# Token gather in rounded and remainder halves, first gather ahead of the branch, last quad without a gather

## What was changed

Token rows are no longer scaled: they are kept as a rounded half and a remainder half in the fp32r type, and a gather is four fp32r matmuls for each 128 features and one for the samples' rows, which hold both halves. The norm factor is gathered per slot (`RSLOT`) and applied at the activation and at the product with up. The gather of the first quad stands ahead of the branch. The chain of the router is shortened, counts are fp32r, and weights of the slots are made after the slots. The last quad does not gather; its down pieces come in two column halves, and the output leaves in three parts. In the load queue, up of quad 2 goes ahead of down of quad 1.

```diff
# TensorE: a tile behind the projection instead of two, tokens in two halves
+            def turn_tokens(k):
...
+                pe.wait_ge(sem("x1_by_gain"), k + 1)
+                for part, x in (("high", X1H), ("low", X1L)):
+                    for t in range(2):
+                        mm = pe.matmul(psum[token_banks[part, t]][:, cols_], x[:, k % 2, P * t:P * (t + 1)], ident_r[:, :],
+                                       start=True, stop=True)
...
+                mm = pe.matmul(psum[2][0:40, cols_], X1H[:, k % 2, SEQ:T + 32], ident_r[:, :], start=True, stop=True)
...
+            for m in range(KT):
+                full(branch_half(opened(("out", m), m % 2), 32 + m, OUT_SPLIT, True, True,
+                                 None if m else "merged_low"), ("out", m))
+                last_use[("out", m // 2)] = ("out", m)
+                if m:
+                    route(m - 1)
+                    if m < KT - 1:
+                        turn_tokens(m - 1)
+            route(KT - 1)
+            turn_tokens(KT - 2)
+            turn_tokens(KT - 1)
...
+            def gather(n, silus=None):
+
+                pe.wait_ge(sem("slots_found"), n + 1)
+                for k in range(KT):
+                    o = psum[4 + k // 4][:, P * (k % 4):P * (k % 4 + 1)]
+                    c = slice(P * (k % 4), P * (k % 4 + 1))
+                    for i, (part, t) in enumerate(((0, 0), (0, 1), (1, 0), (1, 1))):
+                        pe.matmul(o, token_rows(part, t, k // 4)[:, c], one_r[:, P * t:P * (t + 1)],
+                                  start=(i == 0), stop=False)
+                    mm = pe.matmul(o, sample_rows(k)[0:40, :], one_r[0:40, 2 * P:3 * P], start=False, stop=True)
...
+            for b in range(1, 8):
+                pe.wait_ge(drained[b], uses[b])
+            gather(0)
...
-                    if rounds == 1:
-                        gather(n + 1)
+                    if rounds == 1 and not is_last(q):
+                        gather(n + 1, n + 1)
...
+                    down(0)
+                    if is_last(q):
+                        pe.wait_ge(sem("back_ready"), n + 1)
+                        back(0)
+                        pe.wait_ge(sem("last_half_in"), 16 * QUAD)
+                        down(1)
+                    else:
+                        down(1)
+                        pe.wait_ge(sem("back_ready"), n + 1)
+                        back(0)
+                    back(1)
# SyncE's queue
                 next_pieces("gate", 2, 0)
+                next_pieces("up", 2, 0)
+                next_pieces("down", 1, 1)
+                next_pieces("gate", 3, 1)
                 with sp.Fori(0, QUADS // 2 - 2) as it:
-                    for b in range(1, 3):
-                        q = it * 2 + b
-                        next_pieces("down", q, b % 2)
-                        next_pieces("up", q + 1, (b + 1) % 2)
-                        next_pieces("gate", q + 2, b % 2)
+                    for b in range(2):
+                        q = it * 2 + b + 2
+                        next_pieces("down", q, b)
+                        next_pieces("up", q + 1, 1 - b)
+                        next_pieces("gate", q + 2, b)
...
+                for first, end in ((0, 4), (4, 6), (6, KT)):
+                    sp.wait_ge(sem("tile_added"), 2 + KT * QUADS * rounds - (KT - end))
+                    sp.dma_start(outs["yT"][:, first:end, :], X1[:, first:end, :]).then_inc(sem("y_out"), 16)
# ScalarE, for each output tile
-                if m >= 4:
-                    act.wait_ge(sem("x1_tile_used"), m - 3)
-                a.activation(X1SQ[:, m % 4, :], X1[:, m, :], ACT.Square).then_inc(sem("x1_squared"), 1)
+                if m >= 2:
+                    wait_x1_tile(act, m - 2)
+                a.activation(X1SQ[:, m % 2, :], X1[:, m, :], ACT.Square).then_inc(sem("x1_squared"), 1)
+                a.activation(X1H[:, m % 2, 0:T], X1G[:, m % 2, :], ACT.Copy).then_inc(sem("x1_squared"), 1)
...
-                    a.activation(SG, psum[0][:, 0:D_FF], ACT.Silu).then_inc(sem("silu"), 1)
...
+                    a.activation(SG, psum[0][:, 0:D_FF], ACT.Silu, scale=RSLOT[buf if rounds == 1 else 0]
+                                 ).then_inc(sem("silu"), 1)
# VectorE, for each output tile, and the slots ahead of the branch
+                dve.wait_ge(sem("x1_squared"), 2 * m + 2)
+                low_part(v, X1L[:, m % 2, :], X1G[:, m % 2, 0:SEQ], X1H[:, m % 2, 0:SEQ])
+                low_part(v, X1H[:, m % 2, T + 24:T + 32], X1G[:, m % 2, SEQ:T], X1H[:, m % 2, SEQ:T]
+                         ).then_inc(sem("x1_by_gain"), 1)
...
+            find_slots(0, 0)
+            b = wait_filled(dve, "total")
+            drains(v.tensor_reduce(MX2[:, 0:1], b[:, 0:32], AX.X, ALU.max), "total")
+            wait_drained(dve, "total")
+            v.tensor_copy(worst[:, :], MX2[:, 0:1]).then_inc(sem("worst_ready"), 1)
...
+            weigh_slots(0, 0)
+            store_gathered(0)
```

More of the change, by code:

```diff
@@ L419, in branch_high, with token_rows, sample_rows @@
             return branch_highs[h % 4][:, :].rearrange("p (k n) -> p k n", n=P)
+        buffer_of = [CHUNK * (number["out", i] % WBUFS) for i in (1, 2, 3)]
+        HG = tiles("W", P, buffer_of[2], buffer_of[2] + 1024)
+        DOWNED = at("W", buffer_of[2] + 1024, buffer_of[2] + 2048)
+        def token_rows(part, t, half):
+            o = buffer_of[half] + 512 * (2 * part + t)
+            return w_low[:, o:o + 512]
+        def sample_rows(k, n=1):
+            return samples_a[:, P * k:P * (k + n)] if k < 6 else samples_b[:, P * (k - 6):P * (k - 6 + n)]
         place, uses, last_use = {}, [0] * 8, {}
@@ L436, in steps, with quad, is_last @@
         def steps(eng, rounds, body):
-            with eng.Fori(0, QUADS // 2) as it:
-                for b in range(2):
-                    q = it * 2 + b
-                    if rounds == 1:
[L442 to L445, removed]
+            def quad(b, q):
+                if rounds == 1:
+                    body(b, q, q)
+                else:
+                    with eng.Fori(0, rounds) as r:
+                        body(b, q, q * rounds + r)
+            with eng.Fori(0, QUADS // 2 - 1) as it:
+                for b in range(2):
+                    quad(b, it * 2 + b)
+            quad(0, QUADS - 2)
+            quad(1, QUADS - 1)
+        def is_last(q):
+            return isinstance(q, int) and q == QUADS - 1
         def wait_filled(eng, name):
@@ L912, in _ @@
             pe.wait_ge(sem("router_in"), 16)
[L913 to L921, removed]
+            token_banks = {("high", 0): 3, ("high", 1): 4, ("low", 0): 6, ("low", 1): 7, "samples": 2}
@@ L922, in _, with route @@
+            def route(k):
                 if k == 0:
                     opened("route", 5)
[L924 to L933, removed]
+                pe.wait_ge(sem("x1_made"), k + 1)
+                pe.wait_ge(sem("x1_squared"), 2 * k + 1)
@@ L951, in _ @@
-            pe.wait_ge(sem("chosen"), 1)
[L952 to L967, removed]
-            def experts(rounds):
[L970 to L979, removed]
+                if k == KT - 1:
+                    full(mm, "route")
@@ new lines, in turn_tokens @@
+            def turn_tokens(k):
+                half, cols_ = k // 4, slice(P * (k % 4), P * (k % 4 + 1))
+                if k % 4 == 0:
+                    for name, bank in token_banks.items():
+                        opened(("htok", name, half), bank)
+                if k == 0:
+                    pe.wait_ge(sem("tables_rounded"), 1)
+                pe.wait_ge(sem("x1_by_gain"), k + 1)
[3 more added lines that the diff above has]
+                                       start=True, stop=True)
+                        if k % 4 == 3:
+                            full(mm, ("htok", (part, t), half))
+                mm = pe.matmul(psum[2][0:40, cols_], X1H[:, k % 2, SEQ:T + 32], ident_r[:, :], start=True, stop=True)
+                if k % 4 == 3:
+                    full(mm, ("htok", "samples", half))
+                elif k < KT - 2:
+                    mm.then_inc(sem("x1_tile_used"), 1)
@@ new lines, in _ @@
+            turn_tokens(KT - 1)
+            pe.wait_ge(sem("chosen"), 1)
+            pe.wait_ge(sem("tables_rounded"), 2)
+            b = opened("count", 1)
+            m0, m1, m2 = (mask_r[0:rows, EXPERTS * t:EXPERTS * (t + 1)] for t, rows in enumerate((P, P, BATCH_S)))
+            twice = opened("twice", 0)
+            full(pe.matmul(twice[0:40, 0:32], twice_r[0:8, 40:80], m2, start=True, stop=True), "twice")
+            pe.matmul(b[:, 0:32], causal_r[:, :], m0, start=True, stop=True)
@@ new lines, in _ @@
+            pe.matmul(b[:, 32:64], ones_r[:, :], m0, start=True, stop=False)
+            pe.matmul(b[:, 32:64], causal_r[:, :], m1, start=False, stop=True)
+            pe.matmul(b[0:40, 64:96], ones_r[:, 0:40], m0, start=True, stop=False)
```

(131 more changed lines are left out.)

191 lines of the change are left out of this document (89 added, 102 removed).

## What the kernel has to compute

```python
def back(x, gates, y_ssm, y_swa, y_mem, lw):
    ...
    x1 = x + jnp.einsum('bld,de->ble', merged, lw['w_out'])
    h = rms_norm(x1, lw['norm2_g']).reshape(b * L, D_MODEL)
    return x1 + hier_moe(h, lw).reshape(b, L, D_MODEL)

def hier_moe(h, lw):            # 32 experts in 4 groups, two chosen in one group
    ...
    for e in range(MOE_EXPERTS):
        act = jax.nn.silu(h @ lw['w_exp_gate'][e]) * (h @ lw['w_exp_up'][e])
        out = out + comb[:, e:e + 1] * (act @ lw['w_exp_down'][e])
    return out
```

## The kernel as it stood

| | before |
|---|---|
| median of 3 runs | 897.31 us (895.46 to 897.35) |
| profiled execution, its time | 898.09 us |
| its span | 896.3 us |
| TensorE busy | 825.2 us (92%) |
| VectorE busy | 498.2 us (56%) |
| ScalarE busy | 308.6 us (34%) |
| mean granted TensorE clock | 0.959 |
| moved by DMA | 231.89 MB, mean 259 GB/s |

### Profiler output for the unedited kernel

One profiled execution on the slowest core, in us unless ns is written; L12 is line 12 of the kernel. 1 busy time (PEld: TensorE's weight loads), 2 busy tenths in 40 slices (PEclk: granted clock), 3 DMA queues, 4 the chain that ended last, 5 costly groups with the idle time before them and its releaser, 6 DMA issues.

```text
span 896.3 us, 15139 instructions
## 1 busy us (share of the span) xinstructions
PE 825.2 (92%) x6244; PEld 668.7 (75%) x6244; DVE 498.2 (56%) x907; ACT 308.6 (34%) x586; POOL 37.4 (4%) x50
## 2 busy tenths in 40 slices
PE   4999999999899996999998899999789999888987
PEld 4899999899677775778766899998665665445534
DVE  4462889585788449888586548665411222221222
ACT  4344445354333353455642834442200010100100
POOL 0000000001101001111110000000000000000000
PEclk9999999999999999999998999999859999989989
DMA  9235444364537348789899476857814999999991
GB/s 378 109 114 222 166 170 183 142 241 158 188 102 252 101 168 318 261 286 318 280 355 356 175 284 222 309 179 307 336 58 189 412 422 422 422 422 421 421 422 59
DMA packets 35675, 231.89 MB, mean 259 GB/s; under 512 B 3840, under 2 KB 4120, under 8 KB 11152
## 3 DMA queue, kind: packets, MB, share of 16 engines
q1 hardware_dynamic: 27792, 199.56, 56.9%
q0 software_dynamic: 7824, 31.51, 10.7%
HBM read 216.72 MB, written 15.37 MB: 259 GB/s over the span
## 4 chain that ended last, share of the span: by engine, by line
PE 63%; DVE 16%; DMA 15%; ACT 3%; issue 2%; SPq 1%; POOL 0%; DVEq 0%; ACTq 0%; POOLq 0%
PE bank L514 15%; PE bank L886 12%; DMA M<-in_w_exp_down 10%; PE bank L502 8%; PE bank L975 5%; PE bank L1016 4%; PE bank L993 3%; PE bank L553 3%; PE bank L523 2%; DVE at_r L230 2%; DMA W<-in_w_in 2%; PE bank L1028 1%; DVE M L1771 1%; PE bank L586 1%; DMA out_p_ssm<-M 1%
## 5 line engine op out<-in xcount | busy, mean ns | idle before, releaser
L230 DVE TENSOR_TENSOR at_r<-W,at_r 128x1024 fp32r<-128x1024 f32 x100 | 121.3, 1223 | 98.4 <-ACT at_r L1307 64.8
L502 PE MATMUL bank<-HN,W 128*128 128x264 f32 x640 | 154.6, 396 | 2.8 <-DMA W<-in_w_in 2.8
L514 PE MATMUL bank<-at_r,at_r 128*128 128x264 f32 (+1 forms) x1152 | 142.8, 286 | 2.2 <-DVE M L1610 2.2
L502 PEld LDWEIGHTS bank<-HN,W 128*128 128x128 f32 x640 | 122.8, 195 | 28.2 <-DMA W<-in_w_in 3.7
L514 PEld LDWEIGHTS bank<-at_r,at_r 128*128 128x128 f32 x1152 | 141.3, 190 | 3.0 <-DVE at_r L230 2.4
L886 PE MATMUL bank<-at_r,at_r 128*128 128x264 f32 x960 | 120.6, 287 | 5.2 <-DVE at_r L230 5.2
L886 PEld LDWEIGHTS bank<-at_r,at_r 128*128 128x128 f32 x960 | 119.0, 191 | 5.9 <-DVE at_r L230 5.8
L1283 ACT ACTIVATE M<-bank 128x264 f32<-128x264 f32 (+4 forms) x110 | 43.3, 408 | 167.0 <-PE bank L502 86.8
L975 PE MATMUL bank<-M,W 128*128 128x128 f32 (+1 forms) x432 | 83.1, 326 | 3.3 <-DVE M L2135 3.3
L975 PEld LDWEIGHTS bank<-M,W 128*128 128x128 f32 (+1 forms) x432 | 63.5, 202 | 24.6 <-issue 6.7
L1307 ACT ACTIVATE at_r<-W 128x1024 fp32r<-128x1024 f32 x60 | 62.4, 1053 | 18.7 <-PE bank L514 14.8
(11 more groups left out here) (329 smaller groups left out, 930.3 us busy)
## 6 DMA issues: line engine op xcount, KB each, us to landing
W<-in_w_in SPq DMA_DIRECT2D x42, 1024.0 KB, 4.8
M<-in_w_exp_gate SPq DMA_DIRECT2D x32, 1024.0 KB, 22.9
M<-in_w_exp_up SPq DMA_DIRECT2D x32, 1024.0 KB, 23.7
M<-in_w_exp_down SPq DMA_DIRECT2D x32, 1024.0 KB, 15.7
W<-in_w_mem_kv SPq DMA_DIRECT2D x8, 1024.0 KB, 7.0
M<-in_mem_kT SPq DMA_DIRECT2D x8, 1024.0 KB, 6.4
M<-in_state_ssm POOLq DMA_DIRECT2D x8, 1024.0 KB, 9.9
out_s_ssm<-M POOLq DMA_DIRECT2D x8, 1024.0 KB, 8.6
```

The lines of the kernel that those rows point to most:

```text
L230: return eng.tensor_tensor(low, x, high.bitcast(F32), ALU.subtract)
L502: mm = pe.matmul(bank[:, 0:n], w[:, k, P * c:P * (c + 1)], x[:, k, 0:n], start=(k == 0), stop=(k == KT - 1))
L514: mm = pe.matmul(bank[:, 0:n], w[:, k, :], x_[:, k, 0:n], start=(k + i == 0), stop=(k == KT - 1 and i == 2))
```

## On the chip

Change in run time: -0.34%.

| | before | after |
|---|---|---|
| median, same comparison | 896.83 us (894.16 to 897.35, 6 runs) | 893.28 us (892.51 to 894.26, 6 runs) |
| ratio | | 0.9966, 95% interval 0.9951 to 0.9982 |
| span of the profiled execution | 896.3 us | 891.9 us |
| mean granted TensorE clock | 0.959 | 0.926 |

The kernel is 0.34% faster, 3.5 us, and not the 33 us that were forecast.

What follows compares the result with a forecast made beforehand. The prediction took the kernel as bound by the weight stream from 694 to 874 us; gains of 16 (start), 7 (hole) and 10 us (behind the stream) sum to 33, so 897.3 - 33 = 864 us, range 857 to 874 us.

Steps and rivals of the forecast that it cites:

- The start: First gate-weight reload, issued at 676.80 us before the change: forecast near 660.5 us, 16 us earlier.
- the price of the gather: First gather before the first gate: 40 fp32r matmuls estimated at 4 to 5 us in all, saving about 10 us.
- some 6 us from a shorter chain: Ahead of the first reload: earlier one-hot slots, fewer router operations and fp32r counts save some 6 us more.
- The feared wait for two buffers instead of four: Eight output tiles: 4.5 us wait each, 36 us in all, ending near 900 us; slower by over 0.2%: chance 0.02.
- The hole: Weight stream from 677 to 694 us, only 248 GB/s: up of quad 2 ahead of down of quad 1 regains 7 us.
- Behind the stream: After the weight stream ends: dropping the last gather and splitting down and output save 10 us.
- The useless gather of 8.45 us: Last gather, at 873.86 us, behind the weight stream: it goes, as part of the 10 us saved there.
- Gathers in between: Gathers between the first and last: they also shrink, but under the weight stream that gives nothing.
- narrow fp32r matmuls as a risk: Narrow fp32r matmuls may cost as much as fp32, a counterweight of 3 to 8 us.

## Looking back

### Why the prediction was wrong

The forecast was 864 us from three gains: 16 us at the start, 7 us from a hole in the weight stream, 10 us behind the stream. The direction was right, the size was not. Measured were 893.28 us against 896.83 us.

**The main cause.** The forecast took it for granted that the weight stream stays the limit through the eight quads. It did not: TensorE became the limit. The new gather is made of fp32r matmuls of 128 columns, and while they run the granted clock falls from 1.00 to 0.50 (2.4 to 1.2 GHz), as the window of 706 to 708 us of the changed kernel shows, with TensorE busy for all of it. In the rest of the gather four matmuls then take 1.04 us where they took 0.59 us, and down, which comes after it, 5.1 to 6.0 us instead of 3.6. Seven quads took 204.5 us after and 196.5 us before, and so gave back 8 of the 12.4 us that start and end had gained. The right direction is what was left of these two, and the forecast had not counted the second.

That the clock does it is shown in two runs whose quads hold equal work within one execution. With most of the fp32r matmuls twice as wide, a quad took 25.1 us at a clock of 1.00 and 29.2 us at 0.82; with the remainder halves left out of the gather and sixteen fp32 matmuls put in, 26.5 us at 1.00 and 29.0 us at 0.88. That the gather's matmuls bring the clock down is shown by the run that read the same gather as fp32: the clock stayed at 1.00 and down took 3.64 us, all else being as in the changed kernel. Which property of these matmuls does it stays open: twice as wide, they let the clock fall in some quads and not in others. And that the length of the gather at TensorE is what kept the stream from being the limit is shown by the run with the remainder halves left out: waits for down's loads came back into the chain, seven quads took 191.0 us, and the time was 877.01 us. The clock was no higher there (0.81 from 694 to 857 us, 0.80 in the changed kernel), so with less work in the gather the stream was the limit even at a fallen clock, and with the full gather it was not.

An execution with the full gather and the clock held in every quad was not reached, so what the kernel would take then is only an estimate. A quad at the full clock would be about 24.3 us: the 26.5 us of the run with added fp32 matmuls, less the 2.2 us by which its gather was longer. That is below 27.3 us, the mean of the seven quads where the stream was the limit, so the stream would set the pace again, near 191 us for the seven.

The Trainium skill, on the page "TensorE: Matmul & The Clock Gate", section "Part 1: The HAM clock gate", says that the array runs at 1.2 or 2.4 GHz according to how busy it has been of late. The two levels agree with the rows here (0.50 and 1.00). The same part, under "HAM oscillation", tells of idle gaps between matmuls that bring the low level; here it came with a busy time of 2.00 us in a window of 2.00 us, so in this kernel a full busy row was no sign that the clock would stay up.

**The start: 16 us forecast, 6.8 measured.** The step that failed is the price of the gather: "0.10 to 0.12 us for one of 128 at the low clock, 4 to 5 us in all", estimated from fp32r matmuls of 264 columns at the full clock. A matmul of 128 columns took 0.26 us at the low clock (1.04 us for four) and 0.148 us at the full one, more than the 0.125 us of one with 264 columns in the output projection (3.00 us for 24), and the samples' matmul took 0.40 us at the low clock. The first gather took 13.1 us instead of 15.1, 2 us less and not 10. The other part, some 6 us from a shorter chain between projection and gather, held: that chain, from the end of the last projection tile to the gather, shrank by 6.2 us (the tile starts 2.3 us later and the gather 4.0 us earlier). The feared wait for two buffers instead of four did not come: from 612 to 638.7 us TensorE was busy for 26.70 of 26.70 us. A projection tile with the token work behind it took 4.62 us instead of 4.33, and one more tile's tokens are now turned ahead of the last tile; the runs do not separate what each gives to the 2.3 us. The first gate and up took 9.04 us instead of 9.88, which is the rest of the 6.8.

**The hole: 7 us forecast, worth nothing here.** The forecast was that up of quad 2 ahead of down of quad 1 fills it. It filled that place (413 instead of 248 GB/s from 677 to 694 us), but the hole moved: the queue then stood at down of quad 2 until TensorE had finished down of quad 1, with 0 GB/s from 714 to 718 us. With TensorE as the limit its place does not matter: with the gather read as fp32 in both, the old load order took 907.64 us and the new one 908.42 us.

**Behind the stream: 10 us forecast, 6.5 measured.** From the first gate matmul of the last quad to the end, 29.5 us became 23.0. The useless gather of 8.45 us did go. Splitting down and the product back into halves cost some of it: from the first down matmul to the end, the last quad took 12.8 us before and 14.2 us after, where 1 to 2 us less had been counted.

**Gathers in between.** "Gathers in between also shrink, but under the stream that gives nothing": they did not shrink, with some 9 to 11 us in a quad (10.1 us from 701.80 to 711.86 us) against 8.45 us before, and this was where the change hurt. The forecast did name narrow fp32r matmuls as a risk, at 3 to 8 us, but as a price of the matmuls and not as a clock that falls. A busy stage that hides behind transfers has only so much room: TensorE needed 25.2 us for an undisturbed quad before, the stream left 27.3 us for each of the seven on the mean (measured with the high halves alone), and the changed gather took TensorE to 29.2.

### What to carry to other kernels

Before a type is changed because it is faster, look for a matmul of the same type and the same number of columns; here 128 columns took 0.148 us where 264 of the same type took 0.125 us in another loop. Read the granted clock of each stretch after the change, not only the busy time, since stages behind the changed one pay for a fallen clock too. When a stage is bound by transfers, work out how much longer the engine behind them may take before it becomes the limit: here it was about 2 us in a quad of 27, on the mean of seven quads whose first pieces were loaded early. And where a queue issues strictly in order, look for the next load that will block it before a filled hole is counted as a gain.

### What the runs showed of the hardware that was not expected

- The granted clock fell to half part-way through each of the seven gathers of fp32r matmuls with 128 columns in the quads of the changed kernel, with TensorE busy for 2.00 of 2.00 us in the rows around the fall. With the same gather in fp32 it stayed at 1.00.
- An fp32r matmul with weights of 128x128 took 0.148 us at 128 columns and 0.167 us at 256 in the gather, at the full clock; at 264 columns in the output projection 0.125 us.
- The samples' fp32r matmul, with 40 rows, took 0.25 us at the full clock, longer than one with 128 rows (0.148 us).
- More matmuls can cost no time that the runs can tell: with eight fp32 matmuls added to each gather in the quads the ratio to the kernel before was 1.000 (0.9968 to 1.0032) against 0.9966 (0.9951 to 0.9982). In its trace the mean clock of 694 to 857 us was 0.89 instead of 0.80.
